# Attention score products of a decoder layer, grouped by block of keys instead of by key group

### What is the reference?

```python
def _swa_prompt(q, k, v, sinks):
    B, L = q.shape[:2]
    nb = L // WINDOW
    qb = q.reshape(B, nb, WINDOW, ATTN_KV_HEADS, GROUP, HEAD_DIM)
...
    kb, vb = band(k), band(v)
    s = jnp.einsum('bnqhgd,bnkhd->bnhgqk', qb, kb, preferred_element_type=jnp.float32) * ATTN_SCALE
...
    s = jnp.where(mask[None, :, None, None], s + bias, -jnp.inf)
    o = _sink_attend(s, sinks, vb, 'bnhgqk,bnkhd->bnqhgd')
```

### What does the change do?

A score step now makes the products of both key groups with one block of keys, where it made those of one key group with both blocks. Both banks are taken ahead of the first product. In the plan, the value products (`pv`) and some other entries move to other steps, since both groups' probabilities are now complete only after a query block's second score step.

```diff
--- before.py
+++ after.py
@@ -84,19 +84,19 @@
     p[5] = [("q", t, 2), ("q", t, 3), ("kq", t)]
     p[6] = [("sc", t, 0, 0), ("hg", t, 0), ("hg", t, 1), ("qq", t), ("kp", t, 0), ("kp", t, 1)]
     p[7] = [("sc", t, 0, 1), ("hg", t, 2), ("hi", t, 0), ("kp", t, 2), ("kp", t, 3)]
-    p[8] = [("pv", t, 0, 0), ("sc", t, 1, 0), ("hi", t, 1)]
-    p[9] = [("pv", t, 0, 1), ("sc", t, 1, 1), ("as", t, 0), ("hi", t, 2)]
-    p[10] = [("pv", t, 1, 0), ("ka", t, 0), ("hi", t, 3), ("ub", t, 0)]
-    p[11] = [("ou", t, 0), ("sc", t, 2, 0), ("ub", t, 1), ("sr", t, 0), ("ga", t, 0)]
-    p[12] = [("pv", t, 1, 1), ("sc", t, 2, 1), ("as", t, 1), ("hg", t, 3)]
-    p[13] = [("ka", t, 1), ("pv", t, 2, 0), ("on", t, 0)]
-    p[14] = [("ou", t, 1), ("pv", t, 2, 1), ("ub", t, 2), ("tr", t, 0), ("as", t, 2), ("sr", t, 1), ("ga", t, 1)]
-    p[15] = [("sc", t, 3, 0), ("w", t, 0), ("on", t, 1), ("R2", t, 0)]
-    p[16] = [("sc", t, 3, 1), ("tr", t, 1)]
-    p[17] = [("ka", t, 2), ("pv", t, 3, 0), ("N2", t, 0)]
+    p[8] = [("pv", t, 0, 0), ("hi", t, 1), ("hi", t, 2)]
+    p[9] = [("pv", t, 0, 1), ("sc", t, 1, 0), ("as", t, 0), ("hi", t, 3)]
+    p[10] = [("ka", t, 0), ("sc", t, 1, 1), ("ub", t, 0)]
+    p[11] = [("ou", t, 0), ("pv", t, 1, 0), ("ub", t, 1), ("sr", t, 0), ("ga", t, 0)]
+    p[12] = [("pv", t, 1, 1), ("sc", t, 2, 0), ("as", t, 1), ("hg", t, 3)]
+    p[13] = [("ka", t, 1), ("sc", t, 2, 1), ("on", t, 0)]
+    p[14] = [("ou", t, 1), ("pv", t, 2, 0), ("ub", t, 2), ("tr", t, 0), ("sr", t, 1), ("ga", t, 1)]
+    p[15] = [("pv", t, 2, 1), ("w", t, 0), ("as", t, 2), ("on", t, 1), ("R2", t, 0)]
+    p[16] = [("sc", t, 3, 0), ("tr", t, 1)]
+    p[17] = [("ka", t, 2), ("sc", t, 3, 1), ("N2", t, 0)]
     p[18] = [("ou", t, 2), ("ub", t, 3), ("w", t, 1), ("sr", t, 2), ("ga", t, 2), ("S2", t, 0), ("C2", t, 0), ("R2", t, 1)]
-    p[19] = [("ka", t, 3), ("pv", t, 3, 1), ("as", t, 3), ("on", t, 2), ("N2", t, 1)]
-    p[20] = [("ou", t, 3), ("tr", t, 2), ("sr", t, 3), ("ga", t, 3), ("S2", t, 1), ("C2", t, 1)]
+    p[19] = [("pv", t, 3, 0), ("ka", t, 3), ("on", t, 2), ("N2", t, 1)]
+    p[20] = [("pv", t, 3, 1), ("ou", t, 3), ("tr", t, 2), ("as", t, 3), ("sr", t, 3), ("ga", t, 3), ("S2", t, 1), ("C2", t, 1)]
     p[21] = [("w", t, 2), ("on", t, 3), ("R2", t, 2)]
     p[22] = [("X2", t, 0), ("tr", t, 3), ("N2", t, 2)]
     p[23] = [("w", t, 3), ("X2", t, 1), ("S2", t, 2), ("C2", t, 2), ("R2", t, 3)]
@@ -612,15 +612,15 @@
         def hg(t, m):
             tokens(t, ("hg", t, m), "hg", m, (v_m, ("hg", t, m)))
 
-        def sc(t, m, g):
-            if m == 0 and g == 0:
+        def sc(t, m, kh):
+            if kh == 0 and t % 4 == 0 and m == 0:
+                return
+            if m == 0:
                 e.wait_ge(a_m.h, a_m["k", t])
                 e.wait_ge(a_m.h, a_m["q", t, 3])
-            for kh in range(2):
-                if kh == 0 and t % 4 == 0 and m == 0:
-                    continue
-                b = nb(("sc", t, m, g, kh), (a_m, ("sc", t, m, g, kh, 3)))
-                e.matmul(ps[b][:], lhsT=KT[64 * g:64 * g + 64, m + kh, :], rhs=QT[64 * g:64 * g + 64, :, m * 128:(m + 1) * 128],
+            b = [nb(("sc", t, m, g, kh), (a_m, ("sc", t, m, g, kh, 3))) for g in range(2)]
+            for g in range(2):
+                e.matmul(ps[b[g]][:], lhsT=KT[64 * g:64 * g + 64, m + kh, :], rhs=QT[64 * g:64 * g + 64, :, m * 128:(m + 1) * 128],
                          start=True, stop=True).then_inc(p_m.h, p_m.t(("sc", t, m, g, kh)))
 
         def pv(t, m, g):
@@ -970,14 +970,14 @@
             e.wait_ge(v_m.h, v_m[("hg", t, m - 2) if m >= 2 else ("hq", t, m + 2)])
             e.activation(out=TH[m % 2], in_=ps[bk("hg", t, m)][:], func=AF.Tanh, scale=0.5).then_inc(a_m.h, a_m.t(("hg", t, m)))
 
-        def sc(t, m, g):
-            if t < 2 and m == 0 and g == 0:
+        def sc(t, m, kh):
+            if kh == 0 and t % 4 == 0 and m == 0:
+                return
+            if t < 2 and m == 0:
                 for j in (2, 3):
                     n = XON["X", 6 + t, j]
                     e.wait_ge(d_xo[n % 2].h, d_xo[n % 2][n])
-            for kh in range(2):
-                if kh == 0 and t % 4 == 0 and m == 0:
-                    continue
+            for g in range(2):
                 b = bk("sc", t, m, g, kh)
                 e.wait_ge(p_m.h, p_m["sc", t, m, g, kh])
                 for j in range(4):
```

### What does the profiler show before the change?

One profiled execution on the slowest core, in us unless ns is written; L12 is line 12 of the kernel. 1 busy time (PEld: TensorE's weight loads), 2 busy tenths in 40 slices (PEclk: granted clock), 3 DMA queues, 4 the chain that ended last, 5 costly groups with the idle time before them and its releaser, 6 DMA issues.

```text
span 2554.3 us, 43147 instructions; the slowest of 8 cores (2541.8 to 2554.3 us)
## 1 busy us (share of the span) xinstructions
PE 2485.0 (97%) x14008; PEld 1208.9 (47%) x14008; DVE 1249.1 (49%) x2049; ACT 868.4 (34%) x1922; POOL 468.9 (18%) x650
## 2 busy tenths in 40 slices
PE   6999999999998799999999999999999999999998
PEld 3544444444444344544544544444444445445553
DVE  1241414233233555655756655756755656557414
ACT  2221212121214225525526425335245255155120
POOL 3001111111010211312402312312212213113000
PEclk9999999999999899999999999999999999999999
DMA  9959656363747764466654454553543544544431
GB/s 163 167 129 233 150 96 131 57 139 54 146 74 210 211 206 157 162 192 200 198 205 135 139 209 133 178 174 125 190 157 133 182 149 158 182 138 155 148 116 58
DMA packets 132407, 391.83 MB, mean 153 GB/s; under 512 B 20272, under 2 KB 41008, under 8 KB 130096
## 3 DMA queue, kind: packets, MB, share of 16 engines
q1 hardware_dynamic: 114000, 338.60, 40.6%
q0 software_dynamic: 18192, 50.47, 14.0%
HBM read 359.92 MB, written 98.83 MB: 180 GB/s over the span
## 4 chain that ended last, share of the span: by engine, by line
PE 95%; DMA 2%; SPq 1%; issue 0%; ACT 0%; DVE 0%; POOL 0%; POOLq 0%; ACTq 0%; DVEq 0%
PE ps L505 46%; PE ps L533 25%; PE ps L570 7%; PE ps L606 5%; PE ps L690 4%; PE ps L511 2%; PE ps L623 1%; DMA R<-w13a 1%; SPq L1669 1%; PE ps L634 1%; PE ps L558 1%; PE ps L550 1%; PE ps L581 1%; DMA R<-win_b 1%; DMA R<-w13a_b 1%; PE ps L542 0%
## 5 line engine op out<-in xcount | busy, mean ns | idle before, releaser
L505 PE MATMUL ps<-XT,R 128*128 128x512 bf16 x5632 | 1263.5, 380 | 33.9 <-DMA R<-w13a_b 19.0
L505 PEld LDWEIGHTS ps<-XT,R 128*128 128x128 bf16 x5632 | 544.9, 98 | 675.0 <-issue 48.4
L533 PE MATMUL ps<-W,HT 128*128 128x512 bf16 x2816 | 621.7, 379 | 0.0
L1134 DVE TENSOR_TENSOR HT<-SIL,ps 128x512 bf16<-128x512 f32 x352 | 242.2, 688 | 483.5 <-PE ps L505 297.9
L533 PEld LDWEIGHTS ps<-W,HT 128*128 128x128 bf16 x2816 | 272.6, 98 | 315.8
L1131 DVE SCALAR_TENSOR_TENSOR SIL<-SIL,ps 128x512 f32<-128x512 f32 x198 | 135.9, 686 | 373.8 <-PE ps L505 285.5
L1146 DVE SCALAR_TENSOR_TENSOR XR<-ps,XR 128x512 f32<-128x512 f32 x198 | 132.2, 687 | 247.5 <-PE ps L533 164.3
L845 ACT ACTIVATE SIL<-ps 128x512 f32<-128x512 f32 x154 | 92.1, 598 | 410.6 <-PE ps L505 410.5
L843 ACT ACTIVATE SIL<-ps 128x512 f32<-128x512 f32 x198 | 119.0, 601 | 287.1 <-PE ps L505 286.1
L1383 POOL TENSOR_TENSOR lnst<-lnst,cc 128x1 f32<-128x1 f32 x99 | 26.8, 271 | 921.7 <-DVE lnst L1152 921.7
L570 PE MATMUL ps<-XM,R 128*128 128x512 bf16 x832 | 187.4, 379 | 0.0
(11 more groups left out here) (198 smaller groups left out, 2016.1 us busy)
## 6 DMA issues: line engine op xcount, KB each, us to landing
R<-w13b_b SPq DMA_DIRECT2D x176, 512.0 KB, 3.7
R<-win_b SPq DMA_DIRECT2D x99, 512.0 KB, 4.2
x_d<-XR SPq DMA_DIRECT2D x66, 512.0 KB, 5.4
XR<-x_d SPq DMA_DIRECT2D x66, 512.0 KB, 4.6
R<-w13a_b SPq DMA_DIRECT2D x41, 512.0 KB, 4.9
R<-wout_b SPq DMA_DIRECT2D x36, 512.0 KB, 4.5
XR<-xin SPq DMA_DIRECT2D x33, 512.0 KB, 6.3
y<-XR SPq DMA_DIRECT2D x33, 512.0 KB, 2.9
```

Source lines behind the costliest of these rows:

```text
L505: x = e.matmul(ps[pr + i][:], lhsT=R4[:, sl, kc, i * 128:(i + 1) * 128], rhs=XT[:, kc, :], start=(kc == 0), stop=(kc == 7))
L533: x = e.matmul(ps[b][:], lhsT=hTs[u > 0][:, j, :] if m == S else HT[:, j, m * 128:(m + 1) * 128], rhs=W2[:, j * 1024 + h * 512:j * 1024 + ...
L1134: e.tensor_tensor(out=HT[:, j, :], in0=SIL[j % 2][:], in1=ps[pr + 1][:], op=ALU.mult).then_inc(v_f.h, v_f.t((u, j)))
```

### How fast was the old version?

| | |
|---|---|
| time, median of 3 runs | 2555.67 us (lowest 2554.74) |
| the profiled execution | 2555.85 us, span of its slowest core 2554.3 us |
| spans of the 8 cores | 2541.8 to 2554.3 us, granted TensorE clock 0.994 to 0.995 |
| busy share: TensorE, weight loads, VectorE, ScalarE, GpSimd | 97%, 47%, 49%, 34%, 18% |
| share of the chain that ended last | TensorE 95%, DMA 2% |

### What was predicted before the run?

The prediction took TensorE to bound the prompt tiles' mixer: 2555.7 - 13.4 (one pass of 0.216 us in each of 62 steps) = 2542.3 us, with a little for small new waits 2543 us, range 2536 to 2552.

### Did it help?

The kernel now needs 0.52% less time.

| | before | after |
|---|---|---|
| time, median | 2555.2 us | 2543.22 us |
| ratio, 95% interval | | 0.9948 (0.9933 to 0.9964) |
| span of the slowest core in the profiled execution | 2554.3 us | 2540.7 us |
| spans of the 8 cores | 2541.8 to 2554.3 us | 2530.0 to 2540.7 us |
| TensorE, start of the last product of `w` (the output projection, L690) minus that of the first of `features` (L570), core 5 | 2369.2 - 952.6 = 1416.6 us | 2354.7 - 951.0 = 1403.7 us |

The kernel is 0.5% faster, 12 us. The medians are over all runs, the ratio compares only those in which no core ran at a lower granted clock, 4 of the 6 after and 5 of the 6 before. The last two rows bound the stretch that holds all of the prompt tiles' mixer: it is 12.9 us shorter on core 5 and 11.8 us on core 1.

The account below looks back on a forecast made before the run.

Parts of the forecast that it names:

- no difference by a bound of 2%: Whole kernel: half a per cent counts as the same; faster 0.02, same 0.97, slower 0.01.
- TensorE bounds the stretch of the mixer: Prompt tiles' mixer, about 1000 to 2400 us: TensorE always busy, VectorE and ScalarE under two thirds; a saved pass shortens the span.
- Main cause: Score steps: two products on different array halves run at the same time; no overlap, zero gain, about one chance in eight.
- The size, 62 pairs times 0.216 us = 13.4 us: Score steps of the mixer: one pass of 0.216 us saved in each of 62 steps, 13.4 us.
- The extra of a pair beyond its passes: Score pairs: the 0.10 us each costs beyond two passes may stay or partly go, up to 6 us more gained.
- The new slots leave time enough for exponentials and masks: Before value products: 3.45 us of gate products and state work cover exponentials of 1.5 to 3.1 us and a mask, narrowly.
- The feared 1 us for each first value product: Blocks 1 to 3 of 8 tiles: late ScalarE exponentials cost 24 us against 13 gained, 2566 us; no chance given.
- A little for small new waits: Whole kernel: small new waits lift the sum from 2542.3 to 2543 us.

### Why was the prediction right?

The forecast was 2543 us, within 2536 to 2552, and no difference by a bound of 2%. Measured were 2543.22 us after 2555.2 us. That the two agree to 0.2 us is luck: the interval of the ratio is about 4 us wide to either side. The mechanism and the size of its main term are not.

- **TensorE bounds the stretch of the mixer: right.** In the changed kernel it was busy for all but 1.4 us of the 1400 us from 1000 to 2400 us, VectorE for 62% and ScalarE for 43%. When the score pairs were issued twice in the changed kernel, 62 more passes lengthened the kernel back to a ratio of 1.0002 to the kernel before.
- **Main cause, two score products on different halves of the array run at the same time: right, and shown both ways.** A pair fell from 0.53-0.54 to 0.32 us of TensorE's chain, and the 124 products from 37.7 to 24.2 us of busy time, with nearly the same duration for each (381 and 386 ns). With everything of the change kept but both products on partitions 0 to 63, a pair cost 0.54 us and the kernel took 2551.6 us against 2551.99 us for the kernel before beside it (1.0001). With nothing of the change but the second product moved to the other half, a pair cost 0.32 us and the kernel took 2539.54 us (0.9949). The Trainium skill states in "TensorE: Matmul & The Clock Gate", section "Part 3: Packing small matmuls — row/col tiling", that matmuls placed in different tiles of the array run concurrently. This case's traces agree: a lone score product of the kernel before took 0.32 us, and two on different halves took the same 0.32 us.
- **The size, 62 pairs times 0.216 us = 13.4 us: right within 2 us.** The stretch that holds the mixer shrank by 11.8 us on core 1 and 12.9 us on core 5, the kernel by 12.0 us. With TensorE's new waits there added back (1.4 and 0.2 us), it is 13.2 and 13.1 us. The sum left one thing out: the change also joins the four lone score products into two pairs, so 64 blocks become 62. By the 0.21 us that a block costs (next point) this is an estimated 0.4 us more, which doesn't show.
- **The extra of a pair beyond its passes "may stay, or partly go", up to 6 us: it stayed, and only half of it had been seen.** 0.32 us is one pass and still 0.11 us. The extra was held to be 0.10 us a pair; the prediction read the pair's own row and not the row behind it. The 16 full products that follow take 3.56 us instead of 3.45 us, before and after the change alike. With score products of 128 rows in the kernel before, both extras were gone (0.43 us a pair, 1.73 us in place of 1.83 us for the eight products behind it) and the kernel took 2539.6 us (0.9954). So each block of 64-row products (a run with no other product between) costs 0.21 us on the way in and out, about as much as the pass that the change saves, and the changed kernel still pays it. At both borders the load of the next weights began at most 0.01 us before its product, where with 128-row score products it began 0.21 us ahead; such a load lasts 0.09 to 0.10 us. The Trainium skill says in "TensorEngine Tiling (Array Packing)", section Key Properties, that changing the tiling mode drains the engine; the 0.10 to 0.11 us at either border agree with that in direction, but no run here shows the drain itself or tells it from the late load.
- **The new slots leave time enough for exponentials and masks: right.** No wait of TensorE for ScalarE shows between 1000 and 2400 us in the changed kernel, on any core, and with the new slots but both products on one half TensorE's stretch around the mixer was 1416.6 us, the same as before the change. The feared 1 us for each first value product (2566 us) didn't come. The prediction read the slots of one block of queries wrong: in the plan, blocks 0, 1 and 2 have their first value product one step behind their last score product, and block 3 has it two steps behind (steps 17 and 19); nothing in the sum hung on it.
- **"A little for small new waits": there are two.** An output projection waits 0.2 us for VectorE's division behind a value product (L1245). All 8 cores have this wait in every kernel with the new plan, and none has it with the old plan, so it is the price of the plan. The other is a load of output weights, for which TensorE waited 0.7 to 1.2 us once on four of the 8 cores and not at all in the kernel before. It needs neither the new slots nor the overlap: one core waited 0.5 us with the new slots and pairs on one half, one 0.8 us with the old plan and 128-row score products, five 0.4 to 1.0 us with every pair issued twice. What decides it stays open.

### What carries over to other kernels?

When products use half of TensorE's rows and TensorE bounds the stretch, put neighbours on different halves: here it was worth one pass of 0.216 us a pair, and the rest of the plan gave nothing. The plan only had to bring products of the two key groups side by side. Read the price of a block of them from the chain of waits, with the row behind it too: here a change of shape cost 0.21 us in and out, so such products should be gathered into few blocks (a second pair in the same block added only 0.21 to 0.22 us for two products). Products of all 128 rows don't have that price: here a pair of them took 0.43 us with nothing behind it, as long as a lone pair on two halves with its way in and out (0.32 and 0.11 us).

### What did the runs show of the hardware beyond the expected?

A full-row product behind half-row ones started late: a run of 16 took 3.56 us behind a score pair and 3.45 us elsewhere, and 0.10 to 0.11 us more stood in the pair itself. It made no difference to this whether the pair was on one half (0.54 and 3.56 us) or on two (0.32 and 3.56 us), nor whether the block held one product (0.32 and 3.56 us), two or four (0.53 and 3.56 us); with full-row score products it was gone. At these borders the weights were loaded no more than 0.01 us ahead of their product, and 0.21 us ahead between full-row products. The granted clock was 1.00 in all the stretches of the mixer shown, before and after, so none of these differences is one of the clock.
